# Spreading the first half of the u products among the other weights, and the state parameters by TensorE

## The chip, the cores and the metric

The kernel runs on all 8 cores of one Trainium2 chip, as one program on different rows of the input. The metric is the device time of the slowest core in microseconds. Each core has TensorE (PE, with its weight loads PEld), VectorE (DVE), ScalarE (ACT), GpSimd (POOL) and SyncE (SP), which here only issues transfers. Every engine works through its own instructions in order; they wait for each other through semaphores.

## What is computed

One step of a layer, on 512 prompt rows and 8 sequences of 8 new rows. All data are float32.

```python
proj = jnp.einsum('bld,dn->bln', x, w_in)            # 2048 -> 10240
u_a, z_a, b_c, c_c, h_c, z_c, g_a, g_c = jnp.split(proj, SPLIT_POINTS, axis=-1)
# branch A: 64 groups of a complex diagonal state of 64, scanned over the rows
dt = jnp.exp(log_dt)[:, None]
mag, ang = jnp.exp(a_re * dt), a_im * dt
lam_re, lam_im = mag * jnp.cos(ang), mag * jnp.sin(ang)
...
y = gelu(Re(C h) + d * u); y = y * jax.nn.sigmoid(y @ w_glu)
y_a = (y * jax.nn.silu(z_a)) @ w_out_a
# branch B: a causal convolution of width 3
y_c = (b_c * conv3(c_c * h_c) * jax.nn.silu(z_c)) @ w_out_c
out = (jax.nn.sigmoid(g_a) * y_a + jax.nn.sigmoid(g_c) * y_c) @ w_o
return layer_norm(alpha * x + out)                   # and the new states
```

## The kernel before, in words

Each core computes 64 prompt rows and two new sequences (80 rows). Its state at the start of these rows comes from the 448 rows ahead of them: u is computed for four tiles of 128 rows, and a "fold" multiplies a tile's u with the powers of lambda that lead from each row to the tile's end. So every core reads all weights: 232 "halves" of 128 x 1024 floats (512 KB), in a fixed order (`EVENTS`, made by `steps_of_jobs` from the list `JOBS`).

There are two kinds of halves. A half of u (16 of them, 8 for each half, or "side", of u's 1024 columns) is the moving operand: 24 products of 128 x 512 (lines 521 to 523) for 4 tiles and 2 blocks of k, each in three parts of the split floats (high by high, high by low, low by high). ACT makes the high part of the weights and of x (line 735), DVE the low part (line 906). A "turned" half (line 668, `columns`) is the stationary operand, and the 80 own rows of x move over it; it needs no split. A job (za, ga, gc, cc, hc, bc, zc, outc, glu, outa, wo) is four or eight turned halves into one PSUM bank; za, ga, gc, cc, hc, bc, zc read x alone.

SP loads the halves, and the pieces of x that go with the first side, into a ring of `RING` = 8 slots (`STREAM`). A slot is refilled when its turned half has been multiplied (`half_done`) or its half of u has been split (`lo_ready`). So the stream can be at most eight entries ahead of PE. ACT and DVE walk through the same `EVENTS`: before half h they split what is due by h + `AHEAD` (5), then do the S5 work placed at h (their `ssm(h)`), and at a job's end they empty its bank (`consume`). What is placed behind a split waits until that half has landed.

Before, the eight halves of u's first side come first, back to back, then the eight of the second side with six turned halves after each (`BETWEEN`). The last half of u is number 57.

The powers of lambda: POOL computes a*dt and angle/turn for the 4096 states (128 x 32 each). PE turns them into rows (bank 7), DVE copies them, POOL stores them to DRAM, and two broadcasts load them into all 128 partitions (`pw`, 128 x 4096 each). Partition p needs the power 127 - p: ACT takes exp with the scale `back` (line 747), DVE multiplies the angles by `back` and removes whole turns (`power_turns`), ACT takes sines (`power_sines`), DVE makes real and imaginary parts (`power_parts`), in four chunks of 1024 states. The eight folds use them on PE (line 607) and DVE (`fold`), and then the scans of eight blocks of four pairs follow, nine halves apart (`scan_at`).

## Time and profile before

| | us |
|---|---|
| median of 3 runs | 471.35 (469.24 to 487.82) |
| the profiled execution | 468.48 |
| its span on the slowest core (core 7) | 466.7 |
| spans of the other cores | 454.8 to 465.7 |
| PE busy in the span | 388.3 (83%) |
| DVE, ACT, POOL busy | 182.8, 89.1, 59.7 |
| moved by DMA | 133.31 MB |

All rows are from core 7 and count from the start of its span. A busy PE is not one at its peak, since products overlap; what counts is the distance of their starts. "issue" as a releaser is a wait that the profile puts down to no engine, here mostly a transfer. "x1" to "x192" count instructions in a merged row. Halves are numbered as in the program, 0 to 231.

### The profile page before, as it was taken

The numbers are of one execution on the slowest core, as the hardware profiler recorded it, in microseconds if no ns is written. First come the engines' busy times: TensorE is split into PE (matmuls) and PEld (weight loads), VectorE is DVE, ScalarE is ACT, GpSimd is POOL, SyncE is SP. The second block draws the span as 40 slices with busy tenths as digits, with TensorE's granted clock in tenths as the row PEclk, the third lists the DMA queues.
The fourth block names the chain that finished last, engine by engine and source line by source line (L and its number), as shares of the span: only waits on it lengthen the run. The fifth ranks groups of instructions, "written<-read, shape, count | busy, mean of one in ns | idle before, by whom it ended". The sixth has DMA issues, their size and how long they took to land.

```text
span 466.7 us, 17093 instructions; the slowest of 8 cores (454.8 to 466.7 us)
## 1 busy us (share of the span) xinstructions
PE 388.3 (83%) x7977; PEld 357.4 (77%) x7977; DVE 182.8 (39%) x398; ACT 89.1 (19%) x129; POOL 59.7 (13%) x118
## 2 busy tenths in 40 slices
PE   2999999989999877987788797768979777888791
PEld 1888888878888877986677797757869777877790
DVE  2545051992421133576266088754612011001006
ACT  3546228650631411100000000000000000001003
POOL 4840683030000910000000000000000000000000
PEclk9999999999999988999999798999889889888997
DMA  7999799999999997999999988999999999999941
GB/s 211 284 304 335 220 314 295 310 281 281 276 292 299 288 276 233 289 279 322 322 304 307 278 250 288 328 333 303 296 296 318 318 325 318 335 304 307 285 166 56
DMA packets 38262, 133.31 MB, mean 286 GB/s; under 512 B 5408, under 2 KB 6432, under 8 KB 37936
## 3 DMA queue, kind: packets, MB, share of 16 engines
q1 hardware_dynamic: 37872, 128.00, 88.0%
q0 software_dynamic: 320, 4.23, 3.3%
q8 instruction: 62, 1.02, 0.9%
q14 instruction: 8, 0.07, 0.1%
HBM read 131.40 MB, written 0.81 MB: 283 GB/s over the span
## 4 chain that ended last, share of the span: by engine, by line
PE 75%; issue 13%; DVE 5%; DMA 4%; ACT 3%; SPq 0%; DVEq 0%
PE ps L668 53%; PE ps L521 5%; PE ps L523 5%; PE ps L522 5%; DMA raw<-in_w 2%; PE ps L607 2%; DMA raw<-in_xp 1%; DVE pw L940 1%; PE ps L625 1%; PE ps L677 1%; PE ps L635 1%; PE ps L537 1%; PE ps L591 1%; ACT L852 1%; DVE pw L938 1%
## 5 line engine op out<-in xcount | busy, mean ns | idle before, releaser
L668 PE MATMUL ps<-xo,raw 128*64 128x80 f32 (+1 forms) x4608 | 178.3, 237 | 27.7 <-issue 27.5
L668 PEld LDWEIGHTS ps<-xo,raw 128*64 128x64 f32 x4608 | 171.0, 140 | 35.1 <-issue 34.2
L668 PE MATMUL ps<-sgc,raw 128*64 128x80 f32 x1024 | 40.6, 241 | 8.3 <-issue 8.1
L668 PEld LDWEIGHTS ps<-sgc,raw 128*64 128x64 f32 x1024 | 38.9, 143 | 9.5 <-issue 9.0
L906 DVE TENSOR_TENSOR wl<-raw,wh 128x1024 fp32r<-128x1024 f32 x16 | 19.7, 1232 | 63.9 <-ACT wh L735 63.8
L521 PE MATMUL ps<-wh,xh 128*128 128x512 f32 x90 | 36.3, 404 | 1.8 <-DVE wl L906 1.8
L523 PE MATMUL ps<-wh,xl 128*128 128x512 f32 x90 | 35.5, 395 | 0.0
L522 PE MATMUL ps<-wl,xh 128*128 128x512 f32 x90 | 35.5, 394 | 0.0
L668 PE MATMUL ps<-ya,raw 128*64 128x80 f32 x512 | 22.0, 254 | 6.6 <-issue 6.4
L668 PEld LDWEIGHTS ps<-ya,raw 128*64 128x64 f32 x512 | 21.2, 155 | 7.2 <-issue 7.2
L977 DVE TENSOR_TENSOR wp<-ps,b_sm 128x256 f32<-128x256 f32 x24 | 9.4, 418 | 39.5 <-PE ps L607 39.5
L668 PE MATMUL ps<-yc,raw 128*64 128x80 f32 x512 | 20.7, 244 | 3.9 <-issue 3.9
L735 ACT ACTIVATE wh<-raw 128x1024 fp32r<-128x1024 f32 x16 | 16.9, 1059 | 36.6 <-DMA raw<-in_w 36.6
L668 PEld LDWEIGHTS ps<-yc,raw 128*64 128x64 f32 x512 | 19.9, 146 | 4.5 <-issue 4.4
L521 PEld LDWEIGHTS ps<-wh,xh 128*128 128x128 f32 x90 | 16.9, 188 | 6.4 <-DVE wl L906 2.2
L523 PEld LDWEIGHTS ps<-wh,xl 128*128 128x128 f32 x90 | 16.9, 188 | 4.0
L522 PEld LDWEIGHTS ps<-wl,xh 128*128 128x128 f32 x90 | 16.9, 188 | 3.6
L842 ACT ACTIVATE sq<-r_all 128x320 f32<-128x320 f32 x4 | 1.9, 471 | 83.0 <-DVEq L1222 50.4
L961 DVE TENSOR_TENSOR sc_t<-Uc,ps 128x320 f32<-128x320 f32 x8 | 3.9, 487 | 27.7 <-PE ps L625 27.4
L1212 DVE TENSOR_TENSOR r_all<-r_all,ps 128x320 f32<-128x320 f32 x3 | 1.5, 488 | 32.7 <-PE ps L668 32.7
L668 PE MATMUL ps<-yT,raw 128*64 128x80 f32 x256 | 10.9, 251 | 3.4 <-issue 3.4
L668 PEld LDWEIGHTS ps<-yT,raw 128*64 128x64 f32 x256 | 10.6, 153 | 3.6 <-issue 3.6
(207 smaller groups left out, 421.9 us busy)
## 6 DMA issues: line engine op xcount, KB each, us to landing
raw<-in_w SPq DMA_DIRECT2D x232, 512.0 KB, 7.4
pw<-pk_dram POOLq DMA_DIRECT2D x2, 2048.0 KB, 15.1
raw<-in_xp SPq DMA_DIRECT2D x8, 384.0 KB, 10.6
xo<-in_xo SPq DMA_DIRECT2D x4, 260.0 KB, 9.5
out_y<-y_out SPq DMA_DIRECT2D x4, 160.0 KB, 1.8
b_sm<-in_b_sm SPq DMA_DIRECT2D x1, 512.0 KB, 7.5
c_sm<-in_c_sm SPq DMA_DIRECT2D x1, 512.0 KB, 7.5
out_st<-st_out SPq DMA_DIRECT2D x1, 96.0 KB, 6.6
```

The costliest lines, as they stand in the source:

```text
L521: pe.matmul(out, xh_[:, k, :], w_h, start=first, stop=False)
L522: pe.matmul(out, xh_[:, k, :], w_l, start=False, stop=False)
L523: return pe.matmul(out, xl_[:, k, :], w_h, start=False, stop=last)
L537: pe.matmul(ps[:, U_BANKS[0][t], :], xh[:, kk, t * P:(t + 1) * P], wh[0][:, kk * COLS:(kk + 1) * COLS], start=kk == 0, stop=False)
L591: ins = pe.transpose(ps[:, BZ_BANK + ri, i * P:(i + 1) * P], bb[:, ri, kt * QUAD:(kt + 1) * QUAD, :, :].rearrange("p j g c -> p (j g c)"), ...
L607: ins = pe.matmul(ps[STATE * g:STATE * g + STATE, 4 + kt % 2, at:at + NT * GC], pw[ri][:, group * STATE:(group + 1) * STATE], u_pre[:, :, ...
L625: ins = pe.matmul(ps[:, 4 + j, at:at + ROWS], bz[rows_j, kt, ri, :], uT[rows_j, kt, :], start=True, stop=True)
L635: ins = pe.matmul(ps[32 * j:32 * j + 32, 2 + kt // 4, kt % 4 * ROWS:(kt % 4 + 1) * ROWS], cz[:, kt * QUAD + j, ri, :, :].rearrange("p g c ...
L668: ins = pe.matmul(out[at:at + WIDE, :], raw[:, slot, kk * P + at:kk * P + at + WIDE], src[:, first + kk, own], start=first + kk == 0, stop ...
L735: act.activation(high, words, ACT.Copy).then_inc(hi_ready, 1)
L906: tt(low, words, high.bitcast(F32), ALU.subtract).then_inc(lo_ready, 1)
L977: chain.mark(tt(of_tiles(out[:, ri, :, half, :]), x, y, ALU.mult))
```

## The change

Both sides of u now stand among turned halves: five after each half of the first side, six after each of the second. So the halves of u are 0, 6, 12, 18, 24, 30, 36, 42 (first side) and 48, 55, 62, 69, 76, 83, 90, 97 (second). The jobs that come among them are za, cc, hc, bc, zc and the first of ga; their order in `JOBS` is changed. The first five jobs use banks 4 and 5, which the second side of u uses as well. The whole own tile of x (`xo`) is loaded at the start, since turned halves read it from half 1 on.

The broadcasts go. DVE splits the rows of parameters into three parts that add up to the float (`rows_out`), POOL stores these and loads them into three partitions (`rows`), and PE multiplies them by three rows of `back` (`times_back`), 512 states a product, into banks 6 and 7. So PE both spreads and scales. ACT takes exp from these two banks, DVE the angles' turns, in four chunks each: each chunk's products wait until the last chunk has been read. Four of the eight folds come during the second side of u (after each of its first four halves), the scans stand six halves apart instead of nine, and `wh`, `wl` have two buffers instead of four. Buffers of the convolution move to another place.

```diff
-JOBS = [("za", n, KX // 2) for n in range(2)]
-JOBS += [("ga", n, KX // 2) for n in range(4)] + [("gc", n, KX // 2) for n in range(3)]
-JOBS += [(kind, n, KX // 2) for n in range(2) for kind in ("cc", "hc")]
-JOBS += [(kind, n, KX // 2) for n in range(2) for kind in ("bc", "zc")]
-JOBS += [("gc", 3, KX // 2)] + [("outc", n, KH // 2) for n in range(3)]
+JOBS = [(kind, n, KX // 2) for kind, n in (("za", 0), ("za", 1), ("cc", 0), ("hc", 0), ("cc", 1), ("hc", 1),
+                                           ("bc", 0), ("zc", 0), ("bc", 1), ("zc", 1))]
+JOBS += [(kind, n, KX // 2) for kind in ("ga", "gc") for n in range(4)]
+JOBS += [("outc", n, KH // 2) for n in range(3)]
-BETWEEN = 6
+BETWEEN = (5, 6)
+SIDE_JOBS = BETWEEN[0]
...
+    ev, h, sided, room = [], 0, 0, 0
     for i, (kind, n, halves) in enumerate(JOBS):
+            if room == 0 and sided < 2 * PER_SIDE:
+                side = sided // PER_SIDE
+                ev.append(("u", h, side, sided % PER_SIDE))
+                sided, h, room = sided + 1, h + 1, BETWEEN[side]
+            h, room = h + 1, max(room - 1, 0)
...
-            choice = (2, 3) if JOBS[i][0] == "za" else range(SUM_BANK) if begun else (0, 1)
+            choice = (4, 5) if i < SIDE_JOBS else range(SUM_BANK) if begun else (0, 1)
...
-NBUF = 4
+NBUF = 2
+PK_AT = U_HALVES[2]
+SINES_AT = PK_AT
+MAGS_AT = (U_HALVES[4] + 1, U_HALVES[4] + 3, U_HALVES[4] + 5, U_HALVES[5] + 2)
+ANGLES_AT = (U_HALVES[5] + 4, U_HALVES[6] + 1, U_HALVES[6] + 4, U_HALVES[7] + 1)
+POWER_BANK = 6
+UT_AT = U_END + 4
+CZ_AT = U_END + 15
+BZ_AT = [U_END + 12, U_END + 17]
...
-    return U_END + 6 + 3 * kt
+    return (U_HALVES[8] + 4, U_HALVES[9] + 3, U_HALVES[10] + 2, U_HALVES[11] + 1)[kt] if kt < EARLY else \
+        U_END + 3 + 3 * (kt - EARLY)
...
-    return START_AT + NT + 2 + 9 * kt
-BEGIN, SCAN, FORWARD, CH = 1, 2, 3, 8
+    return START_AT + NT + 2 + 6 * kt
...
-U_BANKS = [[0, 1, 2, 3], [4, 5, 6, 7]]
+U_BANKS = [[0, 1, 2, 3], [6, 7, 4, 5]]
+FOLD_BANKS = [(2 if kt < EARLY else 4) + kt % 2 for kt in range(KH)]
...
+    rows = [nc.alloc_sbuf_tensor_at(f"rows{i}", [PARTS, GROUPS * STATE], F32R, offset=e0 + 4 * i * GROUPS * STATE) for i in range(2)]
...
-                for part, at in enumerate(XO_AT):
-                    if s == ("x", at):
+                for part, at in enumerate((("x", 0), ("x", 0), ("h", 1), ("h", 1))):
+                    if s == at:
...
+                        if first and side and U_BANKS[side][t] == POWER_BANK:
+                            pe.wait_ge(turn_ready, 4)
+                        if first and side and bank_jobs[U_BANKS[side][t]]:
+                            pe.wait_ge(bank_free[U_BANKS[side][t]], bank_jobs[U_BANKS[side][t]])
...
+            def times_back(i, row, done):
+                for c in range(2 * i, 2 * i + 2):
+                    ins = pe.matmul(ps[:, POWER_BANK + c % 2, :], back[:, :], rows[row][:, c * COLS:(c + 1) * COLS],
+                                    start=True, stop=True)
+                ins.then_inc(done, 1)
+                for i in range(4):
+                    if h == MAGS_AT[i]:
+                        if i == 0:
+                            pe.wait_ge(pkT_ready, 1)
+                            pe.wait_ge(rows_loaded[0], 16)
+                        else:
+                            pe.wait_ge(mag_ready, i)
+                        times_back(i, 0, mag_done)
+                    if h == ANGLES_AT[i]:
+                        if i == 0:
+                            pe.wait_ge(rows_loaded[1], 16)
+                            pe.wait_ge(mag_ready, 4)
+                        else:
+                            pe.wait_ge(turn_ready, i)
+                        times_back(i, 1, angle_done)
...
-                    for bank in (2, 3):
-                        pe.wait_ge(bank_free[bank], 1)
+                    pe.wait_ge(fold_used, EARLY)
...
-            def magnitudes():
-                act.wait_ge(rows_loaded[0], 16)
-                act.activation(pw[0][:, :], pw[0][:, :], ACT.Exp, scale=back[:, 0:1]).then_inc(mag_ready, 1)
+            def magnitudes(i):
+                cols = slice(i * PCOLS, (i + 1) * PCOLS)
+                act.wait_ge(mag_done, i + 1)
+                act.activation(pw[0][:, cols], both_banks(ps), ACT.Exp).then_inc(mag_ready, 1)
...
-                if h == 4:
+                if h == SINES_AT:
                     compact_sines()
-                if h == POWERS_AT:
-                    magnitudes()
-                for i, at in enumerate((3, 6, 12, 15)):
-                    if h == POWERS_AT + at:
+                for i in range(4):
+                    if h == MAGS_AT[i] + 1:
+                        magnitudes(i)
+                    if h == ANGLES_AT[i] + 3:
                         power_sines(i)
...
-                dve.tensor_copy(pkT[:, :], ps[0:2 * NPAIR, PK_BANK, 0:P]).then_inc(pkT_ready, 1)
+                x = ps[0:2 * NPAIR, PK_BANK, 0:P]
+                high, middle, low = (pkT[:, n, :] for n in range(PARTS))
+                dve.wait_ge(const_loaded, CONST_LOADS)
+                chain.mark(dve.tensor_copy(back[:, :], back_in[:, :]))
+                link(dve.tensor_copy(high, x))
+                link(tt(pk_rest[:, :], x, high.bitcast(F32), ALU.subtract))
+                link(dve.tensor_copy(middle, pk_rest[:, :]))
+                tt(low, pk_rest[:, :], middle.bitcast(F32), ALU.subtract).then_inc(pkT_ready, 1)
...
-                if i == 0:
-                    dve.wait_ge(rows_loaded[1], 16)
-                    dve.wait_ge(const_loaded, CONST_LOADS)
-                link(ts(pw[1][:, cols], pw[1][:, cols], back[:, 0:1], None, ALU.mult))
-                nearest_less(pw[1][:, cols], pt[i % 2][:, :]).then_inc(turn_ready, 1)
+                x = both_banks(ps)
+                dve.wait_ge(angle_done, i + 1)
+                link(ts(pt[i % 2][:, :], x, MAGIC, None, ALU.add))
+                stt(pw[1][:, cols], pt[i % 2][:, :], MAGIC, x, ALU.subtract, ALU.subtract).then_inc(turn_ready, 1)
...
-                for i, at in enumerate((0, 3, 9, 12)):
-                    if h == POWERS_AT + at:
+                for i in range(4):
+                    if h == ANGLES_AT[i] + 1:
                         power_turns(i)
-                for i, at in enumerate((6, 9, 15, 18)):
-                    if h == POWERS_AT + at:
+                    if h == ANGLES_AT[i] + 6:
                         power_parts(i)
-                if h == POWERS_AT + 27:
+                if h == TURNS_AT:
                     turns()
-                if h == POWERS_AT + 31:
+                if h == TURNS_AT + 6:
                     cosines()
...
-            pool.dma_start(pk_dram, pkT[:, :]).then_inc(pk_stored, 16)
+            pool.dma_start(pk_dram.rearrange("c j p -> j c p"), pkT[:, :, :].bitcast(F32)).then_inc(pk_stored, 16)
             pool.wait_ge(pk_stored, 16)
-            for i in (1, 0):
-                src = pk_dram[i * NPAIR:(i + 1) * NPAIR, :].rearrange("j p -> (j p)").unsqueeze(0)
-                pool.dma_start(pw[i][:, :], src.to_broadcast([P, GROUPS * STATE])).then_inc(rows_loaded[i], 16)
+            for i in range(2):
+                pool.dma_start(rows[i][:, :], pk_dram[:, i * NPAIR:(i + 1) * NPAIR, :].rearrange("c j p -> c (j p)"))\
+                    .then_inc(rows_loaded[i], 16)
+            pool.wait_ge(const_loaded, CONST_LOADS)
+            ts(b_less[:, :, :], b_sm[:, :, 1, :], -1.0, None, ALU.mult).then_inc(less_ready, 1)
...
-            link(ts(b_less[:, :, :], b_sm[:, :, 1, :], -1.0, None, ALU.mult))
...
-    back = np.arange(P - 1, -1, -1, dtype=np.float32)[:, None]
+    back = np.broadcast_to(np.arange(P - 1, -1, -1, dtype=np.float32), (3, P))
```

Three places of the order. SP at its start: before, halves 0 to 2 of u (`raw<-in_w`; `par` holds a and dt) with pieces of x (`raw<-in_xp`) and of the own tile (`xo`).

```order
L479 DMA raw<-in_w 128x1024
L485 DMA par<-in_par 128x96
L479 DMA raw<-in_xp 128x768
L482 DMA xo<-in_xo 128x520
L479 DMA raw<-in_xp 128x768
L482 DMA xo<-in_xo 128x520
L479 DMA raw<-in_w 128x1024
L479 DMA raw<-in_xp 128x768
L479 DMA raw<-in_w 128x1024
L479 DMA raw<-in_xp 128x768
L482 DMA xo<-in_xo 128x520
```

After, half 0 of u, one piece of x, the whole own tile and the turned halves 1 to 3 stand there; behind them come the constants, halves 4 and 5, a second piece of x and then half 6, the second of u.

```order
L491 DMA raw<-in_w 128x1024
L497 DMA par<-in_par 128x96
L491 DMA raw<-in_xp 128x768
L494 DMA xo<-in_xo 128x520 x2
L491 DMA raw<-in_w 128x1024
L494 DMA xo<-in_xo 128x520 x2
L491 DMA raw<-in_w 128x1024 x2
```

So the second half of u moved behind five turned halves, and three pieces of x behind the own tile.

ACT at the powers: before, it splits a half of u, then does one exponential over all 4096 states, then the sines.

```order
L735 ACTIVATE wh1<-raw 128x1024 [waits half_done,raw_loaded7]
L747 ACTIVATE pw0_55<-pw0_55,back 128x4096 [waits rows_loaded0]
L753 ACT_TABLE_LOAD
L753 ACTIVATE pt0_57<-pw1_56 128x1024 [waits turn_ready]
L754 ACTIVATE pw1_56<-pw1_56 128x1024 [waits act_step]
L755 ACTIVATE pt0_57<-pt0_57 128x1024
```

After, at halves 24 to 32: the split of a piece of x, of half 30 (`wh1`) and of the own tile stand ahead of the first two chunks; bank 4's job cc is copied between the chunks.

```order
L775 ACTIVATE xh_49<-raw 128x768 [waits raw_loaded3]
L775 ACTIVATE wh1<-raw 128x1024 [waits half_done,raw_loaded4]
L775 ACTIVATE xoh_51<-xo 128x520 [waits xo_loaded3]
L788 ACT_TABLE_LOAD
L788 ACTIVATE pw0_55<-ps 128x1024 [waits mag_done] x2
L901 ACTIVATE ccs_66<-ps 128x328 [waits half_done]
L788 ACTIVATE pw0_55<-ps 128x1024 [waits act_step,mag_done]
```

PE at the same place, after the last product of half 24 (products of `rows0` with `back`, each pair followed by one or two turned halves):

```order
L591 MATMUL ps<-rows0_57,back 128x512 [waits rows_loaded0,pkT_ready]
L591 MATMUL ps<-rows0_57,back 128x512
L708 MATMUL ps<-xo,raw 64x82 [waits raw_loaded6]
L708 MATMUL ps<-xo,raw 64x82 x15
L708 MATMUL ps<-xo,raw 64x82 [waits raw_loaded7]
L708 MATMUL ps<-xo,raw 64x82 x15
L591 MATMUL ps<-rows0_57,back 128x512 [waits mag_ready]
L591 MATMUL ps<-rows0_57,back 128x512
L708 MATMUL ps<-xo,raw 64x82 [waits raw_loaded0]
```

What was one instruction on ACT moved into four pieces that PE and ACT hand to each other.

DVE and ACT ahead of half 48, the first of the second side. Before, DVE has a chunk's turns and the next split with nothing on PE behind them:

```order
L931 TENSOR_SCALAR pw1_56<-pw1_56,back 128x1024
L922 TENSOR_SCALAR pt1_58<-pw1_56 128x1024 [waits dve_step]
L923 SCALAR_TENSOR_TENSOR pw1_56<-pt1_58,pw1_56 128x1024 [waits dve_step]
L906 TENSOR_TENSOR wl2<-raw,wh2 128x1024 [waits hi_ready]
L938 TENSOR_TENSOR pw1_56<-pw0_55,pw1_56 128x1024 [waits mag_ready,turn_sin]
L939 TENSOR_SCALAR pt0_57<-pt0_57 128x1024
L940 TENSOR_TENSOR pw0_55<-pw0_55,pt0_57 128x1024 [waits dve_step]
```

After, DVE (parts of chunk 0, turns of chunk 2, split of half 48, parts of chunk 1, turns of chunk 3):

```order
L985 TENSOR_TENSOR pw1_56<-pw0_55,pw1_56 128x1024 [waits dve_step,mag_ready,turn_sin]
L986 TENSOR_SCALAR pt0_61<-pt0_61 128x1024
L987 TENSOR_TENSOR pw0_55<-pw0_55,pt0_61 128x1024 [waits dve_step]
L978 TENSOR_SCALAR pt0_61<-ps 128x1024 [waits dve_step,angle_done]
L979 SCALAR_TENSOR_TENSOR pw1_56<-pt0_61,ps 128x1024 [waits dve_step]
L947 TENSOR_TENSOR wl0<-raw,wh0 128x1024 [waits hi_ready]
L985 TENSOR_TENSOR pw1_56<-pw0_55,pw1_56 128x1024 [waits mag_ready,turn_sin]
L986 TENSOR_SCALAR pt1_62<-pt1_62 128x1024
L987 TENSOR_TENSOR pw0_55<-pw0_55,pt1_62 128x1024 [waits dve_step]
L978 TENSOR_SCALAR pt1_62<-ps 128x1024 [waits dve_step,angle_done]
L979 SCALAR_TENSOR_TENSOR pw1_56<-pt1_62,ps 128x1024 [waits dve_step]
```

and ACT (split of half 48, evacuation of the first side, two chunks of sines, copy of the job cc from bank 4):

```order
L775 ACTIVATE wh0<-raw 128x1024 [waits half_done,raw_loaded0]
L814 ACTIVATE u_pre_54<-ps 128x512 [waits half_done]
L814 ACTIVATE u_pre_54<-ps 128x512 x2
L816 ACTIVATE u_own_53<-ps 80x512
L817 ACTIVATE u_pre_54<-ps,mask 128x512
L794 ACTIVATE pt0_61<-pw1_56 128x1024 [waits turn_ready]
L795 ACTIVATE pw1_56<-pw1_56 128x1024 [waits act_step]
L796 ACTIVATE pt0_61<-pt0_61 128x1024
L794 ACTIVATE pt1_62<-pw1_56 128x1024 [waits turn_ready]
L795 ACTIVATE pw1_56<-pw1_56 128x1024 [waits act_step]
L796 ACTIVATE pt1_62<-pt1_62 128x1024
L901 ACTIVATE ccs_66<-ps 128x328 [waits q_ready,half_done]
```

The turns of chunk 3 and the copy of bank 4 moved ahead of products on PE: half 48 starts in bank 6 after all turns, and goes on to bank 4.

## Rows read from the trace of the kernel before

**Rows 1.** Page, head and GB/s in 40 slices of the span.
```profile
span 466.7 us, 17093 instructions; the slowest of 8 cores (454.8 to 466.7 us)
GB/s 211 284 304 335 220 314 295 310 281 281 276 292 299 288 276 233 289 279 322 322 304 307 278 250 288 328 333 303 296 296 318 318 325 318 335 304 307 285 166 56
```
**Rows 2.** Busy us (instructions) by stage; then granted clock, DMA share, GB/s.
```profile
core 7: us, PE busy (x) PEld busy (x) DVE busy (x) ACT busy (x) POOL busy (x), PEclk, DMA share, GB/s
9.20:53.70 44.50, 44.47 (x185) 35.89 (x186) 20.52 (x25) 19.70 (x26) 21.63 (x50) 1.00 0.94 290
53.70:151.80 98.10, 96.20 (x1550) 84.22 (x1550) 41.94 (x36) 42.44 (x40) 22.39 (x49) 1.00 0.97 292
151.80:235.00 83.20, 68.79 (x1776) 65.82 (x1775) 36.38 (x109) 10.41 (x22) 12.86 (x11) 0.96 0.94 289
166.60:170.00 3.40, 3.40 (x62) 3.40 (x58) 0.00 (x0) 0.00 (x0) 0.00 (x0) 0.51 1.02 312
235.00:450.30 215.30, 172.66 (x4314) 165.64 (x4310) 75.50 (x207) 9.55 (x29) 0.00 (x0) 0.92 0.96 304
450.30:466.70 16.40, 6.18 (x173) 5.85 (x168) 7.28 (x21) 3.80 (x10) 0.00 (x0) 0.80 0.11 41
```
**Rows 3.** DMA queues: packets, MB, share of 16 engines.
```profile
q0 software_dynamic: 320, 4.23, 3.3%
```
**Rows 4.** Page, DMA issues: count, KB each, median us to landing.
```profile
raw<-in_w SPq DMA_DIRECT2D x232, 512.0 KB, 7.4
pw<-pk_dram POOLq DMA_DIRECT2D x2, 2048.0 KB, 15.1
```
**Rows 5.** Timeline of POOL, 20 to 70 us: start, us, what [idle before <-releaser].
```profile
42.89 0.78 POOL L1372 DMA_DIRECT2D pk_dram<-pkT  x1 [13.40 <-DVE pkT L918]
...
49.25 1.11 POOL L1376 DMA_DIRECT2D pw<-pk_dram  x2 [5.58 <-DMA pk_dram<-pkT]
```
**Rows 6.** Timeline of PE, 95 to 125 us, same columns.
```profile
95.31 0.39 PE L522 MATMUL ps<-wl,xh 128*128 128x512 f32 x1
...
100.73 6.86 PE L668 MATMUL ps<-xo,raw 128*64 128x80 f32 x192
```
**Rows 7.** Timeline of ACT, 0 to 170 us, same columns.
```profile
28.99 1.06 ACT L735 ACTIVATE wh<-raw 128x1024 fp32r<-128x1024 f32 x1 [1.73 <-DMA raw<-in_w]
...
55.94 1.58 ACT L773 ACTIVATE u_pre<-ps 128x512 f32<-128x512 f32 x3 [11.37 <-PE ps L523]
...
57.87 0.69 ACT L776 ACTIVATE u_pre<-ps,mask 128x512 f32<-128x512 f32 x1
```
**Rows 8.** Groups of ACT by form: xcount | busy us, mean ns | idle before.
```profile
L735 ACT ACTIVATE wh<-raw 128x1024 fp32r<-128x1024 f32 x16 | 16.9, 1059 | 36.6 <-DMA raw<-in_w 36.6
...
L753 ACT ACTIVATE pt<-pw 128x1024 f32<-128x1024 f32 x4 | 4.2, 1053 | 4.1 <-DVE pw L923 4.1
...
L753 ACT ACT_TABLE_LOAD x2 | 2.6, 1283 | 0.0
...
L735 ACT ACTIVATE xoh<-xo 128x520 fp32r<-128x520 f32 x4 | 2.5, 625 | 0.0
```
**Rows 9.** Groups of DVE by form up to 165 us, same columns.
```profile
L906 DVE TENSOR_TENSOR wl<-raw,wh 128x1024 fp32r<-128x1024 f32 x16 | 19.7, 1232 | 63.9 <-ACT wh L735 63.8
...
L923 DVE SCALAR_TENSOR_TENSOR pw<-pt,pw 128x1024 f32<-128x1024 f32 x4 | 4.9, 1225 | 0.1
L938 DVE TENSOR_TENSOR pw<-pw,pw 128x1024 f32<-128x1024 f32 x4 | 4.9, 1220 | 0.2 <-DVE sz L1158 0.2
...
L922 DVE TENSOR_SCALAR pt<-pw 128x1024 f32<-128x1024 f32 x4 | 2.8, 694 | 0.1
```
**Rows 10.** Groups of PE by form, same columns.
```profile
L607 PE MATMUL ps<-u_pre,pw 128*64 128x64 f32 x256 | 9.7, 228 | 0.0
```
**Rows 11.** Line 479, the weight loads: issue to landing.
```profile
DMA to landing us min/median/max: 4.2/7.4/14.1
```
**Rows 12.** Timeline of PE, 160 to 172 us, columns as in rows 5.
```profile
166.04 3.16 PE L668 MATMUL ps<-xo,raw 128*64 128x80 f32 x50 [2.65 <-issue]
```

81 lines of the change are left out of this document (40 added, 41 removed).

## The prediction

> **What bounds the kernel now.** I read the page from the top first. The slowest core takes 466.7 us, and from the second to the 38th of 40 slices its DMA engines move 220 to 335 GB/s [rows 1]. The busy time by stage then shows where TensorE is the limit and where the transfers are [rows 2]. From 9.2 to 53.7 us (the eight halves of u's first side) and from 53.7 to 151.8 (the second side, six turned halves after each half of u) PE is busy 44.47 of 44.5 and 96.20 of 98.1 us, and the DMA engines are 94 and 97% busy as well: both are nearly full. From 151.8 PE has work for only 68.79 of 83.2 us and then for 172.66 of 215.3, while the DMA engines stay at 94 to 96%: there the weight stream alone sets the pace, at 289 and then 304 GB/s. After 450.3 almost nothing is moved; 16.4 us of last products and LayerNorm remain.
>
> The stream is nearly all of the traffic, 232 transfers of 512 KB. Next come the two broadcasts of the state parameters, 2048 KB each [rows 4], which the software queue carries at 3.3% of the 16 engines' span, 15.4 us [rows 3]. They are issued at 49.25 us [rows 5], as u's first side ends: PE is full there, and the ring of eight slots can take no more weights until it has freed some. So it is not plain that the broadcasts cost their 15.4 us where they are, and this is the question of the prediction.
>
> **What TensorE costs.** In a half of u, 23 products start between 95.31 and 100.73, 0.236 us apart, so 24 take 5.66 us; six turned halves take 6.86, so one takes 1.143 [rows 6]. A transfer of 512 KB at 304 GB/s takes 1.725 us. A period with six turned halves is then 12.5 us on PE and 12.1 on the DMA engines; the new period with five, which also brings 384 KB of x, is 5.66 + 5.72 = 11.4 on PE and 3.54 MB / 0.304 = 11.64 on the DMA engines. The new pattern is well balanced, and that is its weakness: a wait of PE inside it has no cover.
>
> **The change part by part.** *The traffic.* The broadcasts go (4.19 MB); a store of 96 KB and two loads of 48 KB come. 4.0 MB less at the mean of 133.3 MB in 450.3 us (296 GB/s) is 13.5 us. This is the most that the change can take from a kernel whose DMA engines are never idle; whether it does depends on when PE is through with half 97, the last of u. So I follow PE up to there and count the stream from there on.
>
> *Start.* Half 6, the second of u, now lies behind five turned halves. Up to it the queue moves 7 x 512 + 2 x 384 (x) + 4 x 260 (own tile) + 818 (constants) = 6210 KB, 132 KB more than up to the fifth half of u in before (5 x 512 + 5 x 384 + 3 x 260 + 818), which ACT took, just landed, at 28.99 [rows 7]. So half 6 lands at 29.4; ACT's split (1.06 [rows 8]), DVE's (1.23 [rows 9]) and a signal put it on PE at 31.8. PE has then been through one half of u and five turned ones, and waited in between. From here the stream leads: half 24, the fifth of u, lands at 64.3, starts at 66.7 and ends at 72.4; half 30 lands at 29.4 + 4 x 11.64 = 76.0.
>
> *The magnitudes* (halves 25 to 32). ACT stands in order: it splits half 30 before the first exponential, and so needs half 30 landed: 76.0 + 1.06 + 0.62 (own tile) + 1.28 (table) + 1.05 (1024 columns, priced like the sine of as many [rows 8]) + 0.1 = 80.1. PE comes to half 27 at 72.4 + 0.5 + 2.3 = 75.2 and can't overwrite the two banks until then: **4.9 us** of waiting, with all turned halves queued behind. The pair of products itself is 2 x 0.24, as a u product of the same 512 columns [rows 6]; eight pairs are 3.8 us of PE. The sixth half of u starts at 80.1 + 0.5 + 2.3 + 0.5 + 1.1 = 84.5 and the seventh at 96.9.
>
> *The angles.* DVE loses one multiplication of four, but its turn 1 stands behind the split of half 42. The ring gives that half its slot when half 35 is done (96.9); with the median 7.4 us to landing [rows 4] it is there at 104.3, split at 106.7, and two steps of 0.69 and 1.23 [rows 9] end at 108.7. PE is at half 40 at 106.5: 2.2 us. Half 42 so starts at 111.5, and half 48 is reached at 123.4. There both queues are late at once. DVE has the parts of turn 0 (1.22 + 0.69 + 1.22 [rows 9]), turn 2, a split, parts again and turn 3 in a row and ends near 124. ACT evacuates side one from 117.6 (2.6 us [rows 7]), does two groups of three sines (3 x 1.05, the second after turn 3) and only then copies bank 4, at 127.8. PE needs turn 3 for its first product and bank 4 for its seventh: 3 us in all, and half 48 ends at 132.0.
>
> *The rest of side two.* 42 turned halves (48.0), seven halves of u (39.6) and the four early folds, 9.7 / 8 = 1.2 each [rows 10]: 92.4. PE is through half 97 at **224.4**. The folds cost nothing in the tail of before, where PE idles; here they lie on the path, 4.8 us.
>
> *The stream after that.* The ring then holds halves 98 to 105. The next issue waits for half 98 (1.1) and lands 4.5 later, near the shortest of 4.2 [rows 11]: 230.0 for half 106. 125 halves and c_sm follow, 66.06 MB at 304 GB/s [rows 2]: 217.3. With the 16.4 at the end this is 463.7, against 466.7 on the same core. The run's own time is 1.8 above its span (468.48), so **465 us**: against the median shown of 471.35 1.3% less, against the traced run 0.7%. Changes within 2% of 471.35 (461.9 to 480.8) are about what a measurement of this kernel can't tell from none.
>
> *Bounds.* The small loads of rows have no like in the trace: the nearest are the store of 32 KB, done some 6.4 us after its issue [rows 5], and the broadcasts, 15.1 [rows 4]. DVE's parts of the rows stand behind the split of half 18 (landed at 52.7, split by 55.1) and take under two of its 1.23 us steps: 57; the store brings 63.5; the loads are back at 70 by the lower price and at 79.7 by the upper, against PE at 72.4. The upper makes PE stand 7.3 at half 25 but none at half 27, so 2.4 more in all. I take the lower, as these loads move 48 KB and not 2048. The Trainium skill ("DMA: Bandwidth & Descriptors", rules for kernel authors) says that an outermost dimension below 16 confines a transfer to that many engines, and the loads have three partitions; 16 KB on one engine at a sixteenth of the measured 304 GB/s is an estimated 0.9 us, so by the page a narrow load is slower than its size and still in time. No row of before shows it.
>
> The tail may run at 289 GB/s, as it does while before's folds and first scans are in it, for its first 83 us [rows 2]: 4 us more. The scans stand six halves apart instead of nine, 10.3 us at the stream's pace; the tail rate of 304 already holds six of before's eight, so I price the closer spacing at nothing, with these 4 us as the price if it shows. SP moves the own tile ahead of halves 2 and 3 without a wait; POOL's one negation moves ahead of its power series, long before its use.
>
> **The rivals.** *The waits don't arise, and the saved traffic shows in full.* If five turned halves leave PE behind the stream anyway, the 10.1 us of waits at halves 27, 40 and 48 are gone and half 97 ends at 214: 465 - 10 = 455, the same as 468.5 - 13.5. For it: in before's second side the same table steps held PE up by 1.9 us at most [rows 2]. Against it: there nothing on PE waited for them, and now eight pairs and a bank do. From 3 us fewer waits on, the time leaves the 2% band.
>
> *The clock.* After an idle 2.65 us before 166.04 [rows 12] the granted clock is 0.51 over the 3.4 us from 166.6 [rows 2], so half of 2.4 GHz, and 1.7 us of work is lost. In before this happens where PE idles anyway. The new waits (two at the start while the constants come, then halves 27, 40, 48) and a short one before each other half of u lie where PE is the limit. If eight of them bring the clock down, 8 x 1.7 = 13.6 us: 479; from ten on, 482, it is slower. For it: the wait at half 27 exceeds that gap. Against it: up to half 24 the stream leads and hides such a loss.
>
> *The broadcasts cost nothing where they were, and the new order gains nothing.* The forecast has 3 us in hand: if PE is through half 97 at 227.4 instead of 224.4, the time stays at 468. One more wait like that at half 48 does it.
>
> **How the numbers follow.** The forecast with its waits (458 to 472, the third rival inside it) has 0.55, of which 0.10 lies under 461.9. No waits (448 to 458): 0.32. The clock (472 to 485): 0.13, of which 0.06 is over 480.8. So faster 0.42, same 0.52, slower 0.06; the likeliest case is 465, and the range that leaves about one in ten on either side is 451 to 476.
>
> **What would show it.** In the new profile: no issue of 2048 KB; half 30's split on ACT ahead of the first exponential, and PE idle ahead of the pair at half 27 until ACT is done (4.9 us by the sum); PE idle in half 48 until ACT or DVE; the last half of u ending about 224; the stream at about 304 GB/s from 230. The sum is wrong if half 97 ends before 216 or after 232, if the pairs never wait, or if the DMA engines idle in the tail.

## The result, and the profile after

The changed kernel took 480.78 us (median of 4; 479.08 to 484.50) beside 470.34 for the kernel before: 1.0255 times, with a 95% interval of 1.0153 to 1.0357. On two more chips the ratio was 1.0134 (1.0044 to 1.0223) and 1.0268 (1.0194 to 1.0343). So it is slower, by 1.3 to 2.7%, where 465 us was forecast. The ratios, and the differences between the means of two kernels below, leave out slow executions, in which a die runs at a lower clock or the time is over 1.5% above the kernel's fastest; the medians are of all.

The page of the slowest core, core 1 (head, GB/s in 40 slices, queue, loads; for [rows 1, 3, 4]):

```profile
span 480.4 us, 17131 instructions; the slowest of 8 cores (469.1 to 480.4 us)
GB/s 218 271 327 207 292 316 235 198 259 224 192 206 244 250 253 259 266 274 298 265 277 281 280 291 315 323 323 315 276 312 332 330 324 293 322 326 335 295 107 55
q0 software_dynamic: 112, 0.20, 0.1%
...
raw<-in_w SPq DMA_DIRECT2D x232, 512.0 KB, 6.8
...
rows<-pk_dram POOLq DMA_DIRECT2D x2, 48.0 KB, 7.5
```

The broadcasts are gone (0.20 MB in their queue instead of 4.23), but from the seventh to the 16th slice the stream runs at 192 to 259 GB/s, where it ran at 276 to 310 in all but the last of them. Core 7, on which the forecast was worked out, took 477.3 us. Its busy time by stage (for [rows 2]):

```profile
core 7: us, PE busy (x) PEld busy (x) DVE busy (x) ACT busy (x) POOL busy (x), PEclk, DMA share, GB/s
29.00:71.60 42.60, 42.29 (x577) 35.92 (x577) 10.70 (x19) 13.06 (x18) 8.22 (x18) 0.96 0.95 290
71.60:89.50 17.90, 12.46 (x168) 10.24 (x167) 2.85 (x3) 7.23 (x8) 12.25 (x42) 0.65 0.59 185
77.10:90.70 13.60, 10.48 (x103) 8.63 (x104) 1.89 (x2) 5.53 (x7) 7.92 (x28) 0.50 0.42 129
89.50:132.80 43.30, 39.21 (x564) 32.55 (x562) 22.03 (x24) 18.72 (x22) 0.00 (x0) 0.99 0.74 234
132.80:232.90 100.10, 98.21 (x1666) 86.35 (x1668) 41.17 (x79) 22.27 (x19) 4.47 (x1) 1.00 0.86 270
232.90:459.80 226.90, 183.14 (x4642) 175.16 (x4644) 90.97 (x248) 19.83 (x50) 12.92 (x11) 0.94 0.94 300
459.80:477.30 17.50, 7.26 (x204) 6.93 (x200) 7.29 (x21) 3.82 (x10) 0.00 (x0) 0.78 0.11 38
```

From 71.6 to 132.8 PE is idle for 9.5 us, and the DMA engines stand at 0.59 and 0.74: the ring is full and waits for PE. Up to 232.9 PE is full again and the stream stays at 270 GB/s. What PE waited for there (line and what releases it: total us, times, longest; waits of products alone):

```profile
PE ps L591 <- ACT pw L788: 5.4, 1, 5.4
PE ps L533 <- DVE wl L947: 3.2, 2, 2.9
PE ps L708 <- DMA raw<-in_w: 2.6, 2, 2.4
PE ps L591 <- DVE pw L979: 2.4, 1, 2.4
PE ps L533 <- ACTq L904: 1.8, 1, 1.8
PE ps L533 <- DVE pw L979: 1.8, 1, 1.8
```

The first row is the wait at half 27, the fourth that at half 40, the last two those inside half 48. At half 27 ACT's timeline reads, from the split of half 30 to the end of the first exponential:

```profile
76.24 1.06 ACT L775 ACTIVATE wh<-raw 128x1024 fp32r<-128x1024 f32 x1 [0.80 <-DMA raw<-in_w]
77.21 0.62 ACT L775 ACTIVATE xoh<-xo 128x520 fp32r<-128x520 f32 x1
77.84 1.28 ACT L788 ACT_TABLE_LOAD   x1
79.14 1.02 ACT L788 ACTIVATE pw<-ps 128x1024 f32<-128x1024 f32 x1
```

and PE's (pair 0, halves 25 and 26, pair 1, halves 27 and 28):

```profile
71.64 0.72 PE L591 MATMUL ps<-rows,back 3*128 3x512 f32 x2
72.29 2.49 PE L708 MATMUL ps<-xo,raw 128*64 128x82 f32 x64
80.22 1.22 PE L591 MATMUL ps<-rows,back 3*128 3x512 f32 x2 [5.44 <-ACT pw L788]
81.36 4.64 PE L708 MATMUL ps<-xo,raw 128*64 128x82 f32 x64
```

The exponential ends at 80.16 (80.1 by the sum) and PE stands for 5.44 us (4.9). Behind that the two turned halves take 4.64 instead of 2.49 us: the granted clock is 0.50, so 1.2 GHz, from 77.1 to 90.7. The last product of half 97 ends at 232.89:

```profile
232.49 0.40 PE L535 MATMUL ps<-wh,xol 128*128 128x512 f32 x1
```

The forecast had 224.4 there.

### The profile page after: what moved, and what is told of

It reads as the page before. It is cut to its first block, busy times and chain, and to the rows that moved or that the text cites. A ratio compares the mean times of both kernels' runs of the same rounds, so it can differ in the third digit from the quotient of the medians.

```text
span 480.4 us, 17131 instructions; the slowest of 8 cores (469.1 to 480.4 us)
## 1 busy us (share of the span) xinstructions
PE 402.8 (84%) x7993; PEld 364.4 (76%) x7993; DVE 181.1 (38%) x398; ACT 91.0 (19%) x133; POOL 51.4 (11%) x118
## 4 chain that ended last, share of the span: by engine, by line
PE 73%; issue 10%; DMA 7%; DVE 3%; SPq 3%; ACT 2%; DVEq 0%; ACTq 0%
PE ps L708 52%; DMA raw<-in_w 7%; PE ps L533 6%; PE ps L534 5%; PE ps L535 5%; PE ps L648 2%; SPq L503 2%; SPq L491 1%; PE ps L666 1%; PE ps L717 1%; ACT wh L775 1%; PE ps L676 1%; PE ps L591 1%; DVE wl L947 1%; DVE pw L979 1%
## 5 line engine op out<-in xcount | busy, mean ns | idle before, releaser
L708 PE MATMUL ps<-xo,raw 128*64 128x80 f32 (+1 forms) x4608 | 181.2, 239 | 15.3 <-issue 12.4
L947 DVE TENSOR_TENSOR wl<-raw,wh 128x1024 fp32r<-128x1024 f32 x16 | 21.8, 1364 | 66.5 <-ACT wh L775 66.5
L533 PE MATMUL ps<-wh,xh 128*128 128x512 f32 x90 | 40.2, 446 | 6.1 <-DVE wl L947 2.9
L534 PE MATMUL ps<-wl,xh 128*128 128x512 f32 x90 | 38.1, 424 | 0.0
L535 PE MATMUL ps<-wh,xl 128*128 128x512 f32 x90 | 37.8, 420 | 0.0
L947 DVE TENSOR_TENSOR xl<-raw,xh 128x768 fp32r<-128x768 f32 x8 | 7.7, 959 | 70.3 <-ACT xh L775 70.3
L533 PEld LDWEIGHTS ps<-wh,xh 128*128 128x128 f32 x90 | 18.8, 208 | 12.0 <-DVE wl L947 3.1
L708 PE MATMUL ps<-yc,raw 128*64 128x80 f32 x512 | 20.9, 242 | 4.5 <-issue 4.5
L534 PEld LDWEIGHTS ps<-wl,xh 128*128 128x128 f32 x90 | 18.8, 208 | 3.4
L775 ACT ACTIVATE xh<-raw 128x768 fp32r<-128x768 f32 x8 | 6.8, 846 | 64.0 <-DMA raw<-in_xp 64.0
L1433 POOL TENSOR_TENSOR Us<-pk,trow 128x2560 f32<-128x2560 f32 x1 | 4.5, 4475 | 97.0 <-PE ps L535 97.0
```

The lines of the kernel that those rows point to most:

```text
L533: pe.matmul(out, xh_[:, k, :], w_h, start=first, stop=False)
L534: pe.matmul(out, xh_[:, k, :], w_l, start=False, stop=False)
L535: return pe.matmul(out, xl_[:, k, :], w_h, start=False, stop=last)
L708: ins = pe.matmul(out[at:at + WIDE, :], raw[:, slot, kk * P + at:kk * P + at + WIDE], src[:, first + kk, own], start=first + kk == 0, stop ...
L775: act.activation(high, words, ACT.Copy).then_inc(hi_ready, 1)
L947: tt(low, words, high.bitcast(F32), ALU.subtract).then_inc(lo_ready, 1)
```

## The experiments

Each group ran on one chip beside the kernel before. The two columns of times are means over the eight cores' PE timelines in the profiled execution: the start of half 30, the sixth of u (not given where the order is that of before), and the end of the last product of u (half 97; half 57 in the order of before), with the earliest and latest core.

| kernel | time / before (95%) | half 30 starts | last half of u ends |
|---|---|---|---|
| before | 1 | | 151.8 (150.0 to 153.4) |
| changed, first profile | 1.0255 (1.0153 to 1.0357) | 88.7 | 234.6 (229.7 to 239.5) |
| after_again | 1.0134 (1.0044 to 1.0223) | 89.1 | 232.6 (228.2 to 238.3) |
| powers_first | 1.0001 (0.9957 to 1.0046) | 80.9 | 221.3 (217.8 to 223.5) |
| fill27 | 1.0198 (1.0048 to 1.0349) | 87.8 | 232.6 (228.2 to 235.7) |
| old_order | 1.0149 (1.0022 to 1.0276) | | 164.8 (163.6 to 166.6) |
| narrow | 1.0007 (0.9963 to 1.0050) | | 150.2 (148.7 to 151.3) |
| folds_late | 1.0180 (1.0114 to 1.0245) | 88.5 | 229.1 (222.9 to 232.5) |
| best1 | 0.9911 (0.9878 to 0.9945) | 81.2 | 214.2 (211.9 to 216.5) |
| best2 | 0.9891 (0.9811 to 0.9972) | 79.1 | 212.8 (211.6 to 214.0) |
| order_alone | 1.0258 (1.0209 to 1.0306) | 91.9 | 238.0 (233.7 to 240.1) |
| best2_bcast | 1.0078 (1.0044 to 1.0111) | 89.9 | 225.0 (221.0 to 230.8) |
| mags_first | 1.0085 (1.0045 to 1.0125) | 81.8 | 229.2 (225.7 to 232.5) |
| fill27b | 1.0196 (1.0150 to 1.0242) | 87.0 | 234.7 (232.1 to 237.7) |
| after_c | 1.0268 (1.0194 to 1.0343) | 88.2 | 233.5 (229.4 to 236.1) |
| best2_c | 0.9848 (0.9807 to 0.9889) | 79.4 | 212.6 (209.7 to 216.6) |
| best2_bcast_c | 1.0061 (1.0018 to 1.0103) | 89.7 | 221.5 (218.4 to 223.1) |
| fill27b_c | 1.0248 (1.0198 to 1.0298) | 86.1 | 231.4 (229.0 to 234.1) |

**What were the broadcasts worth in the order of before?** `narrow`, made from the kernel before:

```diff
+            for i in (1, 0):
+                chain.mark(pool.memset(pw[i][:, 256:], 0.0))
...
             pool.wait_ge(pk_stored, 16)
...
-                pool.dma_start(pw[i][:, :], src.to_broadcast([P, GROUPS * STATE]))
+                pool.dma_start(pw[i][:, 0:256], src.to_broadcast([P, 256]))
```

> The kernel before with its two broadcasts cut from 4096 to 256 columns each (the other powers are left out, POOL writes zeros in their place while it waits for the store), so 3.9 MB less traffic and nothing else on PE, ACT or DVE. Theory now (PE is full up to half 57, so the broadcasts lay under PE's work and were free): the last half of u still ends at 150 to 152 us and the time stays within 1% of the kernel before. Rival (that of the prediction: the DMA engines are never idle, so 4 MB cost 13.5 us): 13 us less than before.

465.90 beside 464.84 us, and a ratio of 1.0007 (0.9963 to 1.0050): the 3.9 MB were worth nothing that can be seen, and not 13 us. The stretch in which the broadcasts ran, 51 to 63 us on core 7, before and then in `narrow`:

```profile
51.00:63.00 12.00, 12.00 (x92) 9.75 (x92) 3.32 (x4) 3.57 (x6) 9.66 (x29) 1.00 0.97 250
```
```profile
51.00:63.00 12.00, 12.00 (x90) 9.74 (x90) 3.31 (x4) 6.99 (x7) 9.70 (x28) 1.00 0.30 24
```

PE is busy for 12.00 of 12 us in both, while the share of the DMA engines falls from 0.97 to 0.30 and their rate from 250 to 24 GB/s. So the broadcasts ran in a hole: the ring was full, and no weight would have come in their place. DMA engines at 0.97 were no sign that these bytes cost anything.

**One part alone: PE products in the old order.** `old_order`, made from the changed kernel:

```diff
-BETWEEN = (5, 6)
+BETWEEN = (0, 6)
...
-MAGS_AT = (U_HALVES[4] + 1, U_HALVES[4] + 3, U_HALVES[4] + 5, U_HALVES[5] + 2)
-ANGLES_AT = (U_HALVES[5] + 4, U_HALVES[6] + 1, U_HALVES[6] + 4, U_HALVES[7] + 1)
-POWER_BANK = 6
+MAGS_AT, ANGLES_AT = (10, 12, 14, 17), (19, 21, 24, 26)
+POWER_BANK = 2
...
-EARLY = KH // 2
+EARLY = 0
...
-    return START_AT + NT + 2 + 6 * kt
+    return START_AT + NT + 2 + 9 * kt
...
-U_BANKS = [[0, 1, 2, 3], [6, 7, 4, 5]]
+U_BANKS = [[0, 1, 2, 3], [4, 5, 6, 7]]
```

> One part alone: the powers spread by PE products, no broadcasts, but the order of the kernel before (side one back to back, six turned halves in side two, all folds behind half 57, scans nine apart); the products of the powers go through banks 2 and 3 at halves 10 to 26. Theory (the transfers bound the kernel before, and 4 MB less are worth their share): 13.5 us less than before, 457. Rival (the broadcasts were hidden, as PE is full where they ran): 470, or more by the eight pairs' 4 to 5 us.

As the rival had it, and somewhat more: 1.0149 (1.0022 to 1.0276). The saved bytes were free (`narrow`), and the eight pairs stand on a full PE. Core 7 by stage, and what PE waited for from 9 to 165 us:

```profile
70.60:107.50 36.90, 31.12 (x445) 25.73 (x443) 15.30 (x15) 17.52 (x17) 7.56 (x27) 0.95 0.66 206
```
```profile
PE ps L590 <- DVE pw L978: 3.7, 2, 3.5
PE ps L590 <- ACT pw L787: 2.0, 1, 2.0
```

5.8 us of 36.9 are idle, the pairs are 8 x 0.65 us = 5.2, and the last half of u ends 13.0 us later on the mean of the cores. So the hand-overs make PE wait in this order too.

**One part alone: the new order with broadcasts.** `order_alone` has the exponential, scaling and broadcasts of before in the changed kernel's order:

```diff
-            pool.dma_start(pk_dram.rearrange("c j p -> j c p"), pkT[:, :, :].bitcast(F32))
+            pool.dma_start(pk_dram, pkT[:, :])
...
-                pool.dma_start(rows[i][:, :], ...)
+                pool.dma_start(pw[i][:, :], src.to_broadcast([P, GROUPS * STATE]))
...
-                        times_back(i, 0, mag_done)
-                        times_back(i, 1, angle_done)
```

> The other part alone: the changed kernel's order (five and six turned halves between the halves of u, early folds, scans six apart), but with the two broadcasts, the one exponential and the scaling on DVE of the kernel before, so no products of powers on PE. Theory (the waits that the hand-over between PE, ACT and DVE brings are the loss, and PE is the bound up to half 97): the waits at halves 27 and 40 and the eight pairs go, some 5.5 + 2.4 + 6 of slow clock + 5 of pairs; the 4 MB come back while DMA engines have idle time; the last half of u ends at 216 to 222 instead of 228 to 238 and the time is about 467, ten less than the changed kernel. Rival (the 4 MB cost their 13.5 us in this order): 477 to 481, no gain.

As the rival had it, no gain: 1.0258 beside 1.0134 to 1.0268 of the changed kernel. What is taken from PE comes back as a wait for weights, and the copy of bank 4 holds half 48 up for longer (5.4 us, and 1.6 on core 1 of the changed kernel); half 30 starts at 91.9, later than with the pairs. PE's waits on core 1, from 9 to 230 us:

```profile
PE ps L680 <- DMA raw<-in_w: 8.4, 4, 4.0
...
PE ps L531 <- ACTq L876: 5.4, 1, 5.4
```

In the changed kernel, then, broadcasts and pairs cost about the same. What the 4 MB cost in the new order where no hand-over is in the way was asked in the best version (`best2`, described at the end of this section), first on two chips, then on one.

> best2 with the two broadcasts of the kernel before in place of the rows and the PE products; order, folds, banks and the place of the constants as in best2. It tells what the products themselves are worth where nothing waits for them. Theory (PE is the bound up to half 97, the transfers of 4 MB lie partly in idle time of the DMA engines): eight pairs, 5 us of PE, go, and up to 13.5 us of transfers come: 456 to 466 beside the 459.9 of best2, and I expect it within 1% of best2. Rival (the saved traffic is what best2 lives on): 470 or more.

> best2 with the broadcasts again, on the same chip. Theory (in the changed order side one waits for the stream, so the 4 MB are on the path): the sixth half of u starts 10 us later than in best2_c (90 against 79), the last one ends 10 to 12 us later, and the time is 8 to 12 us above best2_c. Rival (the difference between best2 and best2_bcast was the chip's clock): within 4 us of best2_c.

The theory of the first was wrong: 475.51 us, a ratio of 1.0078 beside 0.9891 for `best2`. On one chip it is 469.11 us with the broadcasts and 459.51 without, and the means differ by 9.2 us. This is what the broadcasts cost more than the eight pairs that they replace, whose 5.2 us on PE are gone here. Core 3 of `best2_bcast_c`, PE's row behind the broadcasts and the stretch around it:

```profile
81.78 4.64 PE L679 MATMUL ps<-xo,raw 128*64 128x82 f32 x64 [7.26 <-DMA raw<-in_w]
...
64.00:90.00 26.00, 15.89 (x195) 13.60 (x190) 2.79 (x3) 4.66 (x5) 12.75 (x50) 0.76 1.00 321
```

The DMA engines are at 1.00, and PE is busy for 15.9 of 26 us: with turned halves among those of u, PE has caught up with the stream there.

**The waits.** `powers_first`:

```diff
@@ ACT's loop @@
                 if e[0] in ("u", "half"):
+                    if e[1] in MAGS_AT:
+                        magnitudes(MAGS_AT.index(e[1]))
                     while left and due(left[0]) <= e[1] + AHEAD:
                         split(left.pop(0))
@@ DVE's loop, at the same place @@
+                    if e[1] in ANGLES_AT:
+                        i = ANGLES_AT.index(e[1])
+                        if i >= 2:
+                            power_parts(i - 2)
+                        power_turns(i)
```

> The changed kernel once more, unaltered, as the anchor of the other three. In its first profile cores 0 to 3 show a third granted clock, 0.81, in 50 to 67 us of their spans, and cores 4 to 7 none; core 7, without it, took 477.3 us and core 1, with it, 480.4. If the 0.81 belongs to this kernel's load, it shows again on four cores and the time is 479 to 484; if it belonged to that one execution or chip, no core shows it and the time is about 477 + 2 = 479.

> ACT's four exponentials and DVE's four groups of turns (with the parts of the chunk before) stand ahead of the split of a half of u, so that none of them waits for a half to land. Theory (waits on TensorE and the slow clock after them): in the changed kernel's core 7 PE is idle 5.4 us at half 27, 2.4 at half 40 and 3.6 at half 48, and the clock is 0.5 for the 13.7 us behind the first of them. Without these the last half of u ends at 217 to 220 instead of 232.9 and the time falls by 12 to 15 us, to 466 to 469. Rival (the stream sets the end, and PE catches up anyway): the last half of u ends earlier, but the time falls by under 4 us, to 477 or more.

The unaltered kernel shows 0.81 on no core here and takes 476.92 us. `powers_first` takes 468.02, and the means differ by 8.3 us: over half of what the theory gave (12 to 15). On core 7 the wait for an exponential is 0.3 us and that for turns 0.4; the copy of bank 4 still holds half 48 up:

```profile
PE ps L533 <- ACTq L902: 2.7, 1, 2.7
...
PE ps L591 <- DVE pw L979: 0.4, 1, 0.4
PE ps L591 <- ACT pw L788: 0.3, 1, 0.3
```

`mags_first` has ACT's half of this edit alone.

> Only ACT's four exponentials stand ahead of the splits; DVE's turns and parts stay where the changed kernel has them. It separates half 27 from halves 40 and 48. Theory: 5.4 us of wait and about 6 us of slow clock behind it go, the sixth half of u starts at 79 to 82 us instead of 85 to 91, and the time falls from 477 to 467 to 469, nearly all of what powers_first gained. Rival (halves 40 and 48 hold PE up by as much): 472 or more.

476.07 us, as the rival had it (472 or more); the mean is 5.5 us under that of `fill27b` (below) on the same chip, where the unaltered kernel did not run. Half 30 starts at 81.8, nearly as in `powers_first`, but the last half of u ends at 229.2, 7.9 us later than there. Of these, 5.1 us have arisen by the end of half 48 (134.3 beside 129.2 us on the mean of the cores; 140.5 in `after_again`): there lie the waits at halves 40 and 48, which make 6.0 us on core 7 of the changed kernel, and the slow clock behind them. The other 2.8 us arise from there to half 97 (94.9 beside 92.1 us), where the cores of this chip show the granted clock of 0.81 of the last section. So the waits behind half 27 weigh nearly as much as the one at it.

**The clock.** `fill27`, and then `fill27b` with products four times as wide:

```diff
                         else:
+                            if i == 1:
+                                pe.wait_ge(bank_free[5], bank_jobs[5])
+                                for n in range(22):
+                                    pe.matmul(ps[:, 5, :], xh[:, 0, 0:P], <512 columns of xh>, start=True, stop=True)
                             pe.wait_ge(mag_ready, i)
```

> 24 products of 128 x 128 whose result nobody reads stand on PE ahead of the wait at half 27; nothing else is altered. The wait stays, but PE is busy in it. Theory (of the loss there, half is the clock): the granted clock stays 1.0 from 77 to 91 us, the sixth half of u starts about 5 us earlier than in the changed kernel (84 to 85 instead of 89.5 on core 7), and the time falls by about 5 us, to 476. Rival (the wait alone costs): the sixth half starts where it did or later, and the time stays within 1.5 us of 481.

> As fill27, but with 22 products of 128 x 512, 0.236 us apart like those of u, in bank 5, so that PE is busy for 5.2 us where it waited 5.5; the wait for the exponential stays behind them. (24 products of 128 columns took 2.9 us only, left 1.6 us idle, and the clock fell all the same.) Theory (the idle time brings the clock down, and that costs as much as the wait itself): the granted clock stays 1.0 behind half 27, the two turned halves after it take 2.5 instead of 4.1 to 4.6 us, the sixth half of u starts at 84 to 86 instead of 88 to 90, and the time is 3 to 5 us under the 476.9 of the unaltered kernel. Rival (the clock falls for another reason): the clock falls to 0.5 near 80 us as before, and the time stays at 477.

`fill27` does not answer the question, since its products were too short: 1.6 us stayed idle, the clock fell, and the two halves took 4.64 us as in the changed kernel. In `fill27b` (core 7: halves 25 and 26, the fill, pair 1, halves 27 and 28) PE does not stand, and the two halves take 2.92 us, at a granted clock of 0.81 and not 0.50:

```profile
73.84 2.49 PE L712 MATMUL ps<-xo,raw 128*64 128x82 f32 x64
76.26 5.28 PE L606 MATMUL ps<-xh 128*128 128x512 f32 x22
81.47 0.78 PE L591 MATMUL ps<-rows,back 3*128 3x512 f32 x2
82.19 2.92 PE L712 MATMUL ps<-xo,raw 128*64 128x82 f32 x64
```

So it was the wait that brought the clock down to 0.50 there. The time, 481.12 us and a ratio of 1.0196, lies among the changed kernel's 1.0134 to 1.0268; what the slow clock costs was asked again on one chip.

> The changed kernel, unaltered, once more, on one chip with the next three. If 0.81 shows here on no core, the ratio to the kernel before is that of after_again, 1.01 to 1.02; if it shows, 1.02 to 1.03.

> The kernel with 22 products in the place of the wait at half 27 again, beside after_c. Theory (the slow clock costs some 2 us on most cores and 5 on a few): the sixth half of u starts 1.5 to 3 us earlier than in after_c on the mean of the cores, and the time differs by 0 to 3 us. Rival (the clock is half of the loss at half 27): 5 us or more under after_c.

The granted clock from 70 to 95 us is 1.00 on every core, where `after_c` has 0.86 to 0.93. Half 30 starts 2.1 us earlier on the mean of the cores, the last half of u ends 2.1 us earlier, and the times can't be told apart (477.00 and 476.50): the slow clock behind half 27 is a small part. From 95 to 133 us the clock still falls in both (to 0.91 on some cores); what it costs behind halves 40 and 48 was not tried by itself. In `after_c` 0.81 shows on cores 6 and 7 (from 419 us on), but the slowest core, core 3, has none of it.

**The folds, half 48 and the start.** `folds_late`:

```diff
-EARLY = KH // 2
+EARLY = 0
...
-        U_END + 3 + 3 * (kt - EARLY)
+        U_END + 3 + 2 * (kt - EARLY)
...
-    return START_AT + NT + 2 + 6 * kt
+    return START_AT + NT + 2 + 5 * kt
```

> The changed kernel with all eight folds behind half 97 (two halves apart, scans five instead of six apart, since the gate products need them at the same place). Theory (up to half 97 PE is the bound, so each early fold is on the path): the last half of u ends 4 to 5 us earlier than in the changed kernel, near 228, and the time falls by about 4 us, to 473 beside the 476.9 of the same chip. Rival (the folds fill PE's idle time, or the closer folds and scans take it back in the tail): the same 477, or more.

The last half of u ends 3.5 us earlier than in `after_again` and 4.4 earlier than in `after_c`. From the end of half 48 to that of half 97 the cores need 88.4 us on the mean, where they need 92.1 in those two: the four early folds cost 3.7 us of PE's path. Whether the time follows is not shown: 474.16 us is on another chip, and the ratio, 1.0180, lies among the changed kernel's. `best1` adds `powers_first` and, at half 48, the first diff here; `best2` adds the second:

```diff
-U_BANKS = [[0, 1, 2, 3], [6, 7, 4, 5]]
+U_BANKS = [[0, 1, 2, 3], [6, 7, 5, 4]]
...
-                    if h == ANGLES_AT[i] + 3:
+                    if h == ANGLES_AT[i] + (3 if i < 3 else 6):
                         power_sines(i)
...
-                if s == ("h", 3):
+                if s == ("h", 7):
                     for name, to in (("ident", ident[:, :]), ("h0", h0[:, :, :, :]), ...
```

> powers_first and folds_late together, and at half 48 the second side starts in banks 6, 7 and 5 and takes bank 4 last, with the sines of chunk 3 behind the copy of bank 4. Theory (waits and folds add up on PE's path): against powers_first (468.0; last half of u ends at 218 to 223) 2.7 us of the wait for the copy, some 2 us of slow clock behind it and 4 us of folds go: the last half of u ends at 210 to 214 and the time is 459 to 462. Rival (from there the stream is the bound): 465 or more.

> best1 with the 818 KB of constants loaded behind half 7 instead of half 3, so ahead of nothing that PE needs for halves 4 to 6. Theory (PE is the bound up to half 97, and at the start it waits for the stream): 818 KB are 2.7 us, the second half of u starts at about 26 instead of 28.8 us, and the time falls by 2 to 3 us against best1. Rival (the stream brings the same bytes before half 24 either way): no change against best1.

> best2 again on the chip of after_c: 0.985 to 0.995 of the kernel before, and 2.5 to 4% under after_c, as its last half of u ends some 20 us earlier (213 against 233 to 235) on the mean of the cores.

460.62 and 459.93 beside 464.84 us, and 459.51 beside 465.76: the last version is faster than the kernel before by 1.1 and 1.5% (both intervals lie under 1, but the gain is under 2%), and by 4% than the changed one on the same chip. The second half of u starts at 25.6 us (29.1 in `best1`), as expected of the constants, but the times of `best1` and `best2` can't be told apart. Core 7 of `best2_c` from half 30 to the end of half 97:

```profile
77.90:210.70 132.80, 132.79 (x2102) 114.75 (x2100) 52.07 (x78) 40.87 (x40) 8.91 (x20) 1.00 0.89 287
```

PE is busy for 132.79 of 132.80 us, at full clock.

## Why the prediction was wrong

**The step that failed** is the time at which PE is through half 97: 224.4 by the sum, 232.9 on the same core and 239.5 on the slowest. The mechanism, that PE's path up to half 97 sets the end, was right: beside `after_c`, `best2_c` takes 20.9 us from that path and 19.0 from the mean time. The prediction's own sign, half 97 after 232, came true. The terms on core 7 were these, measured first and forecast in brackets. The second half of u starts at 29.0 (31.8) and the fifth at 65.8 (66.7), the wait at half 27 is 5.4 (4.9), that at half 40 2.4 (2.2), those at half 48 3.6 (3.0), and from the end of half 48 to that of half 97 it is 92.1 us (92.4): these held within 1 us, but for the start, which came 2.8 us early and gave little of that on.

Two terms failed on the way. The first is the slow clock behind the waits, which the sum had at nothing and the rival on the clock had priced at 1.7 us a wait. From the end of the wait at half 27, 80.22, to half 30 PE takes 9.25 us, where two pairs and three turned halves take 5.0 at full clock; so 4.2 of the 5.0 us by which half 30 starts late, at 89.5, are the clock, which was 0.50 for 13.6 us, and half 30 itself loses 0.6 more. The second is the price of the products: a pair was priced 0.48 and takes 0.65 (71.64 to 72.29), and a turned half of 82 columns was priced 1.14 and takes up to 1.25 (2.49 for two). With that, halves 36 and 42 are late by 1.3 and 0.9 more, and half 48 adds 1.6, of which 0.6 are its waits. Core 7 lost more to the clock than most: on the mean of the cores, filling the wait at half 27 gave back 2.1 us.

**The saved traffic.** 13.5 us was called the most that the change could take, and the third rival, that the broadcasts cost nothing where they were, was left inside the forecast's chance. `narrow` shows that rival to be true of the kernel before. So the changed kernel started with nothing gained there. In its own order broadcasts and pairs cost about the same (`order_alone`), and only without the waits are the broadcasts dearer, by 9.2 us. Neither part alone can be told from both (1.0149 and 1.0258 beside 1.0134 to 1.0268).

**The tail.** From half 97 to the end core 7 took 244.4 us (226.9 and 17.5) for a forecast of 239.3: 4.0 us in the stream, where the prediction had named 4 us as the price of 289 GB/s for its first 83 us, and 1.1 at the end. The first 83 us ran at that rate:

```profile
232.90:315.90 83.00, 72.12 (x1780) 68.76 (x1782) 49.83 (x148) 11.77 (x29) 12.92 (x11) 0.92 0.90 289
```

On the mean of the cores it is 239.5 us (222.2 and 17.3), so this term was about right; what the closer scans cost in it was not tried by itself.

**One core for eight.** The sum followed core 7, the slowest of before. In the changed kernel the last half of u ends between 229.7 and 239.5, and the time is that of the latest core. Core 1 shows a granted clock of 0.81 in stretches of side two and needs 96.2 us from the end of half 48 to that of half 97, 4.1 more than core 7; without any 0.81, in `after_again`, the latest core still ends at 238.3.

**The rivals.** Taking the waits away gives 468, not the 455 of the first rival, since PE's own work, pairs and early folds among it, still fills the time up to 221. The measured time lay in the interval of the rival on the clock (472 to 485, chance 0.13), and part of its mechanism is in the trace (4.2 us behind half 27 on core 7). But filling that wait gave 2.1 us at half 97 and nothing that can be seen in the time, while taking the waits away gave 8.3 us: the waits themselves, the early folds and the spread over the cores are the larger parts. How much of the 8.3 us is the slow clock behind halves 40 and 48 stays open.

**The loads of rows** took 7.5 us from issue to landing, between the bounds of 6.4 and 15.1 and near the lower, and core 7 shows no wait at half 25. The rule of the Trainium skill ("DMA: Bandwidth & Descriptors", rules for kernel authors) on transfers of few partitions gave a small price; the trace agrees that it was small, and doesn't tell it apart from the fixed part of a transfer.

## What to carry to other kernels

Bytes cost what the engine that waits for them waits: at 0.97 of the DMA engines, 4 MB were free beside a full PE behind a full ring, and cost some 9 us more than the products that replaced them where PE had caught up. Before work of PE is spread evenly against a stream, look for every hand-over that PE would wait for (here an exponential behind a split that waits for a weight): an even balance has no cover. Taking such waits away was worth 8.3 us, where the saved traffic by itself was worth nothing until they were gone. Take away a suspected cost by itself before summing it, and forecast the latest of eight cores, not one of them.
